# A hybrid encoder step on 8 cores: small constants awaited later, squares before distance factors, half-split weaving of VectorE's turn work, cache rows later, the last weight in eight DMAs

## Chip, cores, metric

The kernel runs on all 8 cores of one Trainium2 chip. Each core works through its own part of the sequence; no core waits for another. The metric is the device time in microseconds of the slowest core. A profile is one execution, of which the page shows the slowest core.

## What is computed

One inference step of a two-layer model on a prompt of 4 x 4096 rows and 8 short samples of 16 rows, width 1024. Layer A is a recurrent block (rms norm, input product, causal convolution of width 4, gated linear recurrence, gate, output product). Layer B is attention over a window of 128 rows and the own chunk, with 16 query heads and 2 shared key/value heads, sinks and distance factors. Cut to what matters:

```python
def a_layer(x, conv_hist, h0, norm_g, w_in, conv_w, conv_b, wa, ba, wx, bx, lam, w_out):
    u = rms_norm(x, norm_g) @ w_in
    xb, gate = u[..., :D_RNN], u[..., D_RNN:]
    xc, conv_new = causal_conv(xb, conv_hist, conv_w, conv_b)
    h, h_last = rglru(xc, h0, wa, ba, wx, bx, lam)   # r, i = sigmoid(gates); a = exp(8 r logsigmoid(lam))
    y = (h * jax.nn.silu(gate)) @ w_out              # h = a h + sqrt(1 - a^2) i x
    return x + y, conv_new, h_last
# shared_kv: k = rms_norm(heads of rms_norm(x) @ w_kv), v = the other half
# layer B: q = rms_norm(heads of rms_norm(x) @ w_in) / 8, gate = the other half of that product
#   s = q k - slope * distance;  p = exp(s - m) / (sum + exp(sink - m));  o = p v
#   x = x + (o * silu(gate)) @ w_out
```

The outputs are y of prompt and samples, the last 128 rows of keys and values (for the samples: cached rows and new ones), and the recurrence's last states.

## The kernel before, in words

Each core takes 33 tiles of x, of 128 rows, 32 of the prompt and one of a sample's 16 rows. Three tiles make a block of 384 columns, 11 blocks in all; each block has 8 chunks of 128 channels, so that layer A is 88 chunks. The program is written out by hand, engine by engine, as one loop of 106 steps in which each engine works on several chunks at once, each a few steps behind the one before: in step s PE multiplies XP for chunk s (L506), VectorE adds the taps for chunk s-1 (L903), PE the gates GR and GI for chunk s-3 (L519, L524), ACT their tanh and exp (L674 to L680), POOL products for s-4 and s-9 (L1023, L1016), VectorE the scan for s-10 (L932), POOL the gated HG for s-11 (L1046). From block 5 on PE also makes the gate product PG (L536; SG on ACT L688 and VectorE L910) and, in six of the eight steps of a block, half a tile of the output product, PW (L550). VectorE adds it to x in XR (L958, the "half-tile add") and SP stores a finished tile to x1d (L354) and loads the next x into XR (L252, tile 17's 16 rows at L249, behind a memset of XR on POOL, L1078). Semaphores alone set the order between engines; on one engine it is the order of the program.

The opening: SP loads small tables, three x tiles and the distances. ACT waits for lambda's setup (`s_dset`) and the distances, fills EAB, the distance factors, in 16 activations (L581), then makes the exponential of lambda (L583), the squares of x tiles 0 to 2 (`ssq`, L568) and their root (L574). VectorE turns the exponential into the decay constants by some 25 tiny operations (L768 to L779), waits for GAIN, takes the reciprocal (L736) and scales the three tiles (L746). SP transposes them to XNT (L240). POOL loads WinX in four parts (L981), the third and fourth behind the two gate weights, and these behind the third transpose. In step 1 VectorE waits for six small DMAs (`s_const`: key and query gains, sinks, masks, a copy of old key rows) and does seven small operations on them (L962 to L968).

The turn: layer B goes tile by tile, 18 tiles, in 21 iterations of `iteration(i)`: its front part (key/value product L457, P0 for the queries and P1 for the gate L426, squares, root, scaled queries QN L863, keys KN and KD L870 and L880) works on tile i, attention (scores L404, exp L619, PTT L1006, values, OG L819) on tile i-2, the output product (L433) on tile i-3. QN, KD, OG and the normed x go through DMA transposes, issued by SP (L325, L319, L307, L293). Iterations 0 to 2 stand between the last steps of layer A, on each engine at its own step: `S_PE` (PE: 90, 93, 97), `S_AD` (ACT and VectorE: 91, 94, 98), `S_SP` (SP: 91, 94, 98), `S_TURN` (SP, transposes of x tiles 3 and 4: 96, 101). Half-tile products run in steps 91 to 96 and 99 to 104. Iterations 3 to 20 come after the loop.

At step 89 (`S_PRO`) SP loads the cached keys and values into KOUT and VOUT and copies old value rows (L297 to L299, `s_ckv`), POOL sets KD, VA and VAC (L995 to L997), and VectorE waits for both and makes the scaled cache keys in KD (L790) and VAC (L795); SP transposes KD to K2C, which only the last tile reads. At step 98 POOL issues one DMA for the whole output weight of layer B, WoutB (L1084), float32 to bfloat16 on the way.

Of the kernel before, what the change touches and what calls it, by code (L numbers as in the profile page):

```python
# [13 lines left out]
NCH = 8  # L14
# [24 lines left out]
S_TURN = {96: 3, 101: 4}  # L39
# [7 lines left out]
def build(seq=SEQ):  # L47
# [98 lines left out]
    SGB = [sb("SGB%d" % i, [128, D]) for i in range(3)]  # L146
    X1T = [XNT[1][:, :, X0 + 128 * i:X0 + 128 * (i + 1)] for i in range(3)]
# [68 lines left out]
    def sp():  # L216
# [78 lines left out]
        def prologue():  # L295
            e.wait_ge(s_x, NG)
            e.dma_start(out=KOUT[:, :], in_=ck).then_inc(s_ckv, 16)  # L297
            e.dma_start(out=VOUT[:, :], in_=cv).then_inc(s_ckv, 16)
            e.dma_start(out=sv[0:128 - NS, :], in_=cv[NS:128, :]).then_inc(s_ckv, 16)  # L299

        def iteration(i):
# [9 lines left out]
            if f == 0:  # L311
                e.wait_ge(s_kdc, 1)
                e.dma_start_transpose(out=K2C[:, :, :, :].rearrange("p k r t -> p (k r) t"),
                                      in_=KD[:, :, :, :].rearrange("p k r t -> p (k r t)")).then_inc(s_k2c, 16)
# [24 lines left out]
        for s in range(NSTEP):  # L339
# [20 lines left out]
            if s == S_PRO:  # L360
                prologue()
# [17 lines left out]
    def pe():  # L379
# [4 lines left out]
        def iteration(i):  # L384
# [174 lines left out]
    def act():  # L559
# [17 lines left out]
        e.wait_ge(s_dset, 4)  # L577
        e.wait_ge(s_dist, 16)
# [145 lines left out]
    def dve():  # L724
# [60 lines left out]
        def prologue():  # L785
            e.wait_ge(s_x, NG)
            e.wait_ge(s_ckv, 48)
            e.wait_ge(s_kdz, 1)
            for par in range(2):
                ins = e.tensor_tensor(KD[:, :, par, par * 64:par * 64 + 64],  # L790
# [5 lines left out]

        def iteration(i):
# [62 lines left out]
            if full:  # L860
                if f >= 2:
                    e.wait_ge(s_qnt[(f - 1) % 3], 16 * ((f + 1) // 3 if (f - 1) % 3 else (f - 1) // 3))
                e.tensor_tensor(QN[:, :].rearrange("p (h d) -> p h d", d=HD), P0[:, :].rearrange("p (h d) -> p h d", d=HD),  # L863
                                R19[:, 0:16].unsqueeze(2).to_broadcast([128, 16, HD]),
                                ALU.mult)._wait_ge(s_r19, f + 1).then_inc(s_qn, 1)
            if att:
                attn(2)
            if front:
                e.wait_ge(s_kd, f)
                e.tensor_tensor(KN[:, :].rearrange("p (k d) -> p k d", k=2),  # L870
                                PM[:, 0:128].rearrange("p (k d) -> p k d", k=2),
                                R19[:, 16:18].unsqueeze(2).to_broadcast([128, 2, HD]),
                                ALU.mult)._wait_ge(s_r19, f + 1).then_inc(s_kn, 1)
                if f == 0:
                    e.wait_ge(s_k2c, 16)
                else:
                    e.wait_ge(s_k2t[(f - 1) % NAH], 16 * ((f - 1) // NAH + 1))
                e.wait_ge(s_kn, f + 1)
                for par in range(2):
                    ins = e.tensor_tensor(KD[:, :, par, par * 64:par * 64 + 64],  # L880
                                          KN[:, :].rearrange("p (k d) -> p k d", k=2),
                                          GKQ[:, :].unsqueeze(1).to_broadcast([128, 2, HD]), ALU.mult)
# [295 lines left out]
```

## Time and profile before

| | us |
|---|---|
| three runs | 906.55, 903.64, 905.7 (median 905.7) |
| the profiled execution | 905.7 |
| its span, core 1 (the slowest) | 904.7 |
| spans of the eight cores | 879.6 to 904.7 |
| PE, VectorE, ACT, POOL busy on core 1 | 637.8, 613.6, 544.1, 514.7 |
| mean granted TensorE clock, core 1 / core 4 (fastest) | 0.867 / 0.891 |

The time is that of the slowest core and holds about 1 us more than the span from its first to its last instruction. Busy time counts what an engine executes, not what it waits for; a number in brackets in a row of the timeline is the idle time of that engine just before the instruction, with what ended it.

### The profile page before, as it was taken

The numbers are of one execution on the slowest core, as the hardware profiler recorded it, in microseconds if no ns is written. First come the engines' busy times: TensorE is split into PE (matmuls) and PEld (weight loads), VectorE is DVE, ScalarE is ACT, GpSimd is POOL, SyncE is SP. The second block draws the span as 40 slices with busy tenths as digits, with TensorE's granted clock in tenths as the row PEclk, the third lists the DMA queues.
The fourth block names the chain that finished last, engine by engine and source line by source line (L and its number), as shares of the span: only waits on it lengthen the run. The fifth ranks groups of instructions, "written<-read, shape, count | busy, mean of one in ns | idle before, by whom it ended". The sixth has DMA issues, their size and how long they took to land.

```text
span 904.7 us, 13657 instructions; the slowest of 8 cores (879.6 to 904.7 us)
## 1 busy us (share of the span) xinstructions
PE 637.8 (71%) x3777; PEld 332.9 (37%) x3777; DVE 613.6 (68%) x1090; ACT 544.1 (60%) x820; POOL 514.7 (57%) x515
## 2 busy tenths in 40 slices
PE   0325465655657689999999675277888898889855
PEld 0112232222324344444445331134445454445432
DVE  2345878788788978786979734128877868868843
ACT  4335786777858676757576543116667676576440
POOL 1114878888787978575858821015454545545451
PEclk9967887887779978878889887779999999999977
DMA  7576935762441515252333313934356566654221
GB/s 151 117 86 175 175 93 141 142 137 69 106 114 39 151 54 146 94 132 93 109 126 83 108 47 102 165 98 93 95 127 131 118 122 113 123 124 81 83 65 39
DMA packets 128800, 98.74 MB, mean 109 GB/s; under 512 B 102367, under 2 KB 110455, under 8 KB 128727
## 3 DMA queue, kind: packets, MB, share of 16 engines
q1 hardware_dynamic: 119223, 87.91, 39.6%
q0 software_dynamic: 9504, 9.96, 7.5%
q8 instruction: 33, 0.54, 0.2%
q14 instruction: 40, 0.33, 0.1%
HBM read 64.67 MB, written 18.19 MB: 92 GB/s over the span
## 4 chain that ended last, share of the span: by engine, by line
PE 23%; issue 20%; ACT 17%; POOL 16%; DVE 11%; DMA 10%; SPq 2%; DVEq 0%; ACTq 0%; POOLq 0%
PE PW L550 6%; PE XP L506 4%; PE PG L536 4%; POOL TI L1016 4%; POOL PTT L1006 4%; DMA WinX<-w_in_a 3%; POOL A L1023 3%; ACT PE L619 3%; PE P L433 3%; ACT A L703 2%; POOL XCb L1034 2%; DMA QNT<-QN 2%; ACT XNK L568 2%; POOL WinB L1069 1%; PE GR L519 1%
## 5 line engine op out<-in xcount | busy, mean ns | idle before, releaser
L1006 POOL TENSOR_TENSOR PTT<-PE,EAB 128x1024 bf16<-128x1024 f32 x68 | 145.2, 2136 | 147.2 <-ACT PE L619 147.1
L506 PE MATMUL XP<-XNT,WinX 128*128 128x387 bf16 (+1 forms) x704 | 159.2, 381 | 32.4 <-DMA XNT<-XNK 31.4
L903 DVE SCALAR_TENSOR_TENSOR TI<-XP,PVT,TI 128x384 f32<-128x384 f32 (+1 forms) x264 | 154.1, 592 | 8.9 <-ACT TI L668 7.7
L519 PE MATMUL GR<-XCb,WG 128*128 128x384 bf16 (+1 forms) x176 | 50.3, 373 | 124.0 <-POOL XCb L1034 104.4
L1034 POOL CAST XCb<-TI 128x384 bf16<-128x384 f32 (+1 forms) x88 | 74.6, 847 | 110.2 <-DVE TI L903 110.0
L619 ACT ACTIVATE PE<-PS,MNEG 128x1024 f32<-128x1024 f32 x68 | 75.2, 1106 | 102.8 <-PE PS L404 102.8
L426 PE MATMUL P<-WinB,XNT 128*128 128x512 bf16 x544 | 126.9, 382 | 5.7 <-DVE XS L823 5.2
L932 DVE TENSOR_TENSOR_SCAN TI<-LA,HC,TI 128x384 f32<-128x384 f32 (+1 forms) x88 | 115.0, 1306 | 3.6 <-POOL TI L1016 3.5
L1016 POOL TENSOR_TENSOR TI<-A,TI 128x384 f32<-128x384 f32 (+1 forms) x88 | 103.4, 1174 | 24.6 <-ACT A L703 24.4
L506 PEld LDWEIGHTS XP<-XNT,WinX 128*128 128x128 bf16 x704 | 78.8, 113 | 103.8 <-issue 67.8
L668 ACT ACTIVATE TI<-XP,PVT 128x384 f32<-128x384 f32 (+1 forms) x88 | 58.2, 661 | 89.2 <-PE XP L506 76.9
L550 PE MATMUL PW<-WoutA,HG 128*128 128x512 bf16 (+1 forms) x288 | 81.4, 434 | 32.7 <-DVE XR L958 32.7
L536 PE MATMUL PG<-XNT,WinG 128*128 128x384 bf16 (+1 forms) x384 | 82.8, 369 | 14.0 <-DVE SG L910 13.6
L943 DVE SCALAR_TENSOR_TENSOR TI<-GI,TI 128x384 f32<-128x384 f32 (+1 forms) x88 | 47.6, 541 | 59.0 <-ACT GI L676 58.5
L1023 POOL TENSOR_TENSOR A<-LA 128x384 f32<-128x384 f32 (+1 forms) x88 | 83.8, 952 | 0.0
L674 ACT ACTIVATE GR<-GR,BAH 128x384 f32<-128x384 f32 (+1 forms) x88 | 48.0, 546 | 56.6 <-PE GR L519 55.9
L426 PEld LDWEIGHTS P<-WinB,XNT 128*128 128x128 bf16 x544 | 51.1, 99 | 61.3 <-issue 9.2
L819 DVE TENSOR_TENSOR OG<-TMPO,SGB 128x256 bf16<-128x256 f32 x68 | 71.2, 1047 | 2.3
L519 PEld LDWEIGHTS GR<-XCb,WG 128*128 128x128 bf16 x176 | 15.4, 105 | 150.6 <-issue 145.4
L433 PE MATMUL P<-WoutB,OGT 128*128 128x512 bf16 x272 | 67.1, 403 | 4.9 <-DMA OGT<-OG 4.9
L1046 POOL TENSOR_TENSOR HG<-TI,SG 128x384 bf16<-128x384 f32 (+1 forms) x48 | 46.5, 971 | 30.1 <-PE PW L550 25.4
L958 DVE TENSOR_TENSOR XR<-XR,PW 128x512 f32<-128x512 f32 (+1 forms) x36 | 24.6, 685 | 53.2 <-PE PW L550 53.2
(124 smaller groups left out, 1112.7 us busy)
## 6 DMA issues: line engine op xcount, KB each, us to landing
XS<-xt SPq DMA_DIRECT2D x32, 512.0 KB, 4.2
x1d<-XR SPq DMA_DIRECT2D x18, 512.0 KB, 2.7
XR<-xt SPq DMA_DIRECT2D x17, 512.0 KB, 3.8
BST<-w_in_b SPq DMA_DIRECT2D x16, 512.0 KB, 5.5
XS<-x1d SPq DMA_DIRECT2D x9, 512.0 KB, 4.5
X<-x1d SPq DMA_DIRECT2D x9, 512.0 KB, 5.0
yp<-XS SPq DMA_DIRECT2D x8, 512.0 KB, 2.9
yp<-X SPq DMA_DIRECT2D x8, 512.0 KB, 3.0
```

Source lines behind the costliest of these rows:

```text
L426: ins = e.matmul(P[:, half * 512:(half + 1) * 512], X1T[f % 3][:, kc, :], WinB[:, kc, c0 + half * 512:c0 + (half + 1) * 512], start=(kc == ...
L433: ins = e.matmul(P1[:, half * 512:(half + 1) * 512], v3(OGT)[:, kc, :], WoutB[:, kc, half * 512:(half + 1) * 512], start=(kc == 0), stop=( ...
L506: ins = e.matmul(XP[s % NXP][:, 0:n + 3], WinX[:, kc, c * 128:(c + 1) * 128], XNT[k % 2][:, kc, X0 - 3:X0 + n], start=(kc == 0), stop=(kc ...
L536: ins = e.matmul(PG[j % 2][:, 0:n], WinG[:, kc, cj * 128:(cj + 1) * 128], XNT[kj % 2][:, kc, X0:X0 + n], start=(kc == 0), stop=(kc == NCH ...
L550: ins = e.matmul(PW[0:n, :], HG[:, (8 * (kt - FULL0) + kc) % NHG, off:off + n], WoutA[:, kc, f * 512:(f + 1) * 512], start=(kc == 0), stop ...
L619: e.activation(PX[st % 2][:, :], PS[:, :], AF.Exp, bias=MNEG[:, 0:1])._wait_ge(s_sc, g + 1).then_inc(s_exp, 1)
L903: e.scalar_tensor_tensor(TI[:, g % NTI, 0:n], XP[g % NXP][:, t:t + n], PVT[:, 8 * t + cg:8 * t + cg + 1], TI[:, g % NTI, 0:n], ALU.mult, A ...
L932: ins = e.tensor_tensor_scan(t[:, 0:n], l[:, 0:n], t[:, 0:n], HC[:, cj:cj + 1], ALU.mult, ALU.add)
L1006: e.tensor_tensor(PTT[st % 2][:, :].rearrange("p (b j q) -> p b j q", b=2, j=4), PX[st % 2][:, :].rearrange("p (b j q) -> p b j q", b=2, j=4),
L1016: e.tensor_tensor(TI[:, j % NTI, 0:n], A2[:, j % NA2, 0:n], TI[:, j % NTI, 0:n], ALU.mult)._wait_ge(s_ti, j + 1).then_inc(s_b, 1)
L1023: e.tensor_tensor(A2[:, j % NA2, 0:n], LA[:, j % NLA, 0:n], LA[:, j % NLA, 0:n], ALU.mult)._wait_ge(s_ea, j + 1).then_inc(s_a2, 1)
L1034: e.tensor_copy(XCb[:, g % NXC, 0:n], TI[:, g % NTI, 0:n])._wait_ge(s_cv, 3 * g + 3).then_inc(s_xcb, 1)
```

## The change

Five edits:

1. ACT: the exponential of lambda, the three squares and the root stand ahead of the wait for the distances and the 16 activations of EAB.
2. VectorE: the wait for the six small DMAs and the seven operations on them move from step 1 to step 24.
3. VectorE: the scaled queries and keys of iterations 0 to 2 leave `iteration` and become `queries(f)` and `keys(f)`, at the end of steps 92 (keys of tile 0), 96 and 100 (queries and keys of tiles 1 and 2); the rest of these iterations stays at 91, 94 and 98. SP's transposes of x tiles 3 and 4 go from steps 96 and 101 to 97 and 102.
4. The cache rows: SP loads them in iteration 3 instead of step 89, VectorE scales them at the head of iteration 4 into KDC, a view of the old XCb buffer, and SP transposes that in iteration 5. POOL clears KDC at step 89, behind a wait for the last GI product. The first keys wait for the memset of KD instead of K2C's transpose.
5. POOL loads WoutB in eight DMAs of 128 rows, one at the end of each of steps 98 to 105 (at step 100 behind the memset of XR), and PE waits for all eight.

```diff
-S_TURN = {96: 3, 101: 4}
+S_KQ, S_TURN = {92: 0, 96: 1, 100: 2}, {97: 3, 102: 4}
+S_CST, S_WOB = 24, 98
...
+    KDC = XCb[:, :, :].rearrange("p a b -> p (a b)")[:, 0:512]
...
 # SP
-        def prologue():
-            e.wait_ge(s_x, NG)
-            e.dma_start(out=KOUT[:, :], in_=ck).then_inc(s_ckv, 16)
-            e.dma_start(out=VOUT[:, :], in_=cv).then_inc(s_ckv, 16)
-            e.dma_start(out=sv[0:128 - NS, :], in_=cv[NS:128, :]).then_inc(s_ckv, 16)
...
-            if f == 0:
+            if f == 3:
+                e.dma_start(out=KOUT[:, :], in_=ck).then_inc(s_ckv, 16)
+                e.dma_start(out=VOUT[:, :], in_=cv).then_inc(s_ckv, 16)
+                e.dma_start(out=sv[0:128 - NS, :], in_=cv[NS:128, :]).then_inc(s_ckv, 16)
+            if f == 5:
                 e.wait_ge(s_kdc, 1)
...
 # PE, iteration 4
-                    e.wait_ge(s_woutb, 16)
+                    e.wait_ge(s_woutb, 16 * NCH)
...
 # ACT
         e.wait_ge(s_dset, 4)
+        e.activation(SMALL[:, 8:16], SMALL[:, 0:8], AF.Exp, scale=-1.0)._wait_ge(s_lam, 1).then_inc(s_laexp, 1)
+        ssq(0)
+        ssq(1)
+        ssq(2)
+        root3(0)
         e.wait_ge(s_dist, 16)
         for h in range(N_HEADS):
...
-        e.activation(SMALL[:, 8:16], SMALL[:, 0:8], AF.Exp, scale=-1.0)._wait_ge(s_lam, 1).then_inc(s_laexp, 1)
-        ssq(0)
-        ssq(1)
-        ssq(2)
-        root3(0)
...
 # VectorE
+            if i == 4:
+                caches()
...
-            if full:
-                if f >= 2:
...
+            if full and i >= 3:
+                queries(f)
             if att:
                 attn(2)
-            if front:
-                e.wait_ge(s_kd, f)
...
+            if front and i >= 3:
+                keys(f)
...
-            if s == 1:
+            if s == S_CST:
                 e.wait_ge(s_const, 16 * NCONST)
...
-            if s == S_PRO:
-                prologue()
             if s in S_AD:
                 iteration(S_AD[s])
+            if s in S_KQ:
+                if S_KQ[s] >= 1:
+                    queries(S_KQ[s])
+                keys(S_KQ[s])
...
 # POOL
             e.memset(KD[:, :, :, :].rearrange("p k r t -> p (k r t)"), 0.0).then_inc(s_kdz, 1)
+            e.wait_ge(s_i, NG)
+            e.memset(KDC, 0.0).then_inc(s_kdz, 1)
...
-            if s == 98:
+            if S_WOB <= s < S_WOB + NCH:
+                kc = s - S_WOB
                 e.wait_ge(s_scan, NG)
                 e.wait_ge(s_b, NG)
-                e.dma_start(out=WoutB[:, :, :], in_=w_out_b.rearrange("(c p) n -> p c n", p=128)).then_inc(s_woutb, 16)
+                e.dma_start(out=WoutB[:, kc, :], in_=w_out_b[kc * 128:(kc + 1) * 128, :]).then_inc(s_woutb, 16)
```

`caches`, `queries` and `keys` hold the bodies of the old `prologue` and of the two removed parts of `iteration`.

## Rows read from the trace of the kernel before

**Rows 1.** Windows view, core 1, recurrent stage: stretch, length, busy (x instructions), PEclk, DMA.

```profile
90.00:500.00 410.00, 309.61 (x1451) 155.75 (x1450) 330.94 (x517) 298.89 (x485) 321.21 (x383) 0.83 0.44 111
```

**Rows 2.** Timeline, core 1, opening: start, us, engine, line, operation, [idle before <-releaser].

```profile
12.08 5.00 ACT L581 ACTIVATE EAB<-DISTM 128x256 bf16<-128x256 f32 x16
...
17.29 0.17 DVE L768 TENSOR_SCALAR SMALL<-SMALL 128x8 f32<-128x8 f32 x1 [9.09 <-ACT SMALL L583]
...
19.55 1.06 ACT L568 ACTIVATE XNK<-XS 128x1024 bf16<-128x1024 f32 x1
...
20.72 1.28 ACT L574 ACT_TABLE_LOAD   x1
...
25.08 0.18 DVE L736 RECIPROCAL RS<-SM 128x3 f32<-128x3 f32 x1 [0.26 <-DVE CH L779]
...
33.20 7.58 PE L506 MATMUL XP<-XNT,WinX 128*128 128x387 bf16 x32 [26.97 <-DMA XNT<-XNK]
...
52.61 0.22 DVE L962 TENSOR_TENSOR SMALL<-GK,GQ 128x64 f32<-128x64 f32 x1 [13.79 <-DMA sk<-ck]
...
59.96 2.23 PE L506 MATMUL XP<-XNT,WinX 128*128 128x387 bf16 x8 [0.69 <-DMA WinX<-w_in_a]
...
82.79 2.75 PE L506 MATMUL XP<-XNT,WinX 128*128 128x387 bf16 x8 [4.40 <-DMA XNT<-XNK]
```

**Rows 3.** Timeline, core 1, 509 to 546.

```profile
513.82 0.98 POOL L1046 TENSOR_TENSOR HG<-TI,SG 128x384 bf16<-128x384 f32 x1
...
515.29 1.08 DVE L790 TENSOR_TENSOR KD<-KOUT,GQ 128x128 bf16<-128x128 f32 x2 [4.96 <-DMA sv<-cv]
...
517.02 2.08 PE L536 MATMUL PG<-XNT,WinG 128*128 128x288 bf16 x8 [5.87 <-DVE SG L910]
...
528.57 1.57 PE L536 MATMUL PG<-XNT,WinG 128*128 128x288 bf16 x8 [4.26 <-DVE SG L910]
...
545.42 0.69 DVE L958 TENSOR_TENSOR XR<-XR,PW 128x512 f32<-128x512 f32 x1 [7.65 <-PE PW L550]
```

**Rows 4.** Timeline, core 1, 546 to 633.

```profile
554.70 1.23 DVE L863 TENSOR_TENSOR QN<-P,R 128x1024 bf16<-128x1024 f32 x1 [7.07 <-ACT R L600]
...
558.25 3.57 PE L550 MATMUL PW<-WoutA,HG 128*128 128x512 bf16 x8 [10.11 <-DVE XR L958]
...
564.89 0.95 POOL L1084 DMA_DIRECT2D WoutB<-w_out_b  x1
...
569.47 9.30 SPq L325 DMA_TRANSPOSE QNT<-QN  x1
...
586.76 1.23 DVE L863 TENSOR_TENSOR QN<-P,R 128x1024 bf16<-128x1024 f32 x1 [17.70 <-DMA QNT<-QN]
...
605.74 0.62 PE L404 MATMUL PS<-QNT,K 128*128 128x128 bf16 x8
...
629.71 3.62 PE L433 MATMUL P<-WoutB,OGT 128*128 128x512 bf16 x16
```

**Rows 5.** Tile views, core 1, opening: landing of three x tiles, then of GAIN.

```profile
DMA to landing us min/median/max: 6.1/11.1/12.3
...
DMA to landing us min/median/max: 16.2/16.2/16.2
```

**Rows 6.** Timeline, core 4, opening: constants, then XP of steps 4 and 8.

```profile
45.31 0.22 DVE L962 TENSOR_TENSOR SMALL<-GK,GQ 128x64 f32<-128x64 f32 x1 [6.00 <-DMA sk<-ck]
...
54.45 2.75 PE L506 MATMUL XP<-XNT,WinX 128*128 128x387 bf16 x8 [2.48 <-DMA WinX<-w_in_a]
...
78.05 2.75 PE L506 MATMUL XP<-XNT,WinX 128*128 128x387 bf16 x8 [4.94 <-DMA XNT<-XNK]
```

**Rows 7.** Tile view of WoutB, core 1.

```profile
DMA to landing us min/median/max: 20.9/20.9/20.9
```

**Rows 8.** Waits view, core 3, 125 to 180: waited for, total, times, longest.

```profile
PE XP L506 <- DMA XNT<-XNK: 13.0, 1, 13.0
```

**Rows 9.** Windows view, core 4, the recurrent stage.

```profile
90.00:500.00 410.00, 300.62 (x1497) 154.89 (x1498) 342.21 (x537) 305.04 (x499) 338.20 (x403) 0.87 0.44 116
```

More of the change, by code:

```diff
@@ L310, in iteration @@
             g = f - 1
[L311 removed]
+            if f == 3:
[3 more added lines that the diff above has]
+            if f == 5:
                 e.wait_ge(s_kdc, 1)
[L313 to L314 removed]
+                e.dma_start_transpose(out=K2C[:, :, :, :].rearrange("p k r t -> p (k r) t"), in_=KDC).then_inc(s_k2c, 16)
             if 0 <= g < NV:
@@ L795, in prologue, with queries, keys @@
             e.tensor_copy(VAC[:, :, 0:HD], VOUT[:, :].rearrange("p (k d) -> p k d", k=2))
+        def queries(f):
+            if f >= 2:
+                e.wait_ge(s_qnt[(f - 1) % 3], 16 * ((f + 1) // 3 if (f - 1) % 3 else (f - 1) // 3))
+            e.tensor_tensor(QN[:, :].rearrange("p (h d) -> p h d", d=HD), P0[:, :].rearrange("p (h d) -> p h d", d=HD),
+                            R19[:, 0:16].unsqueeze(2).to_broadcast([128, 16, HD]),
+                            ALU.mult)._wait_ge(s_r19, f + 1).then_inc(s_qn, 1)
+        def keys(f):
+            e.wait_ge(s_kd, f)
+            e.tensor_tensor(KN[:, :].rearrange("p (k d) -> p k d", k=2),
+                            PM[:, 0:128].rearrange("p (k d) -> p k d", k=2),
+                            R19[:, 16:18].unsqueeze(2).to_broadcast([128, 2, HD]),
+                            ALU.mult)._wait_ge(s_r19, f + 1).then_inc(s_kn, 1)
+            if f == 0:
+                e.wait_ge(s_kdz, 1)
+            else:
+                e.wait_ge(s_k2t[(f - 1) % NAH], 16 * ((f - 1) // NAH + 1))
+            e.wait_ge(s_kn, f + 1)
+            for par in range(2):
+                ins = e.tensor_tensor(KD[:, :, par, par * 64:par * 64 + 64],
+                                      KN[:, :].rearrange("p (k d) -> p k d", k=2),
+                                      GKQ[:, :].unsqueeze(1).to_broadcast([128, 2, HD]), ALU.mult)
+            ins.then_inc(s_kd, 1)
+            if f >= NV - 2:
+                e.tensor_tensor(KOUT[:, :].rearrange("p (k d) -> p k d", k=2),
+                                KN[:, :].rearrange("p (k d) -> p k d", k=2),
+                                GK[:, :].unsqueeze(1).to_broadcast([128, 2, HD]), ALU.mult).then_inc(s_kout, 1)
         def iteration(i):
@@ L859, in iteration @@
                 resid(1)
-            if full:
-                if f >= 2:
[L862 to L865, printed above, removed]
+            if full and i >= 3:
+                queries(f)
             if att:
                 attn(2)
-            if front:
-                e.wait_ge(s_kd, f)
[L870 to L882, printed above, removed]
-                ins.then_inc(s_kd, 1)
-                if f >= NV - 2:
-                    e.tensor_tensor(KOUT[:, :].rearrange("p (k d) -> p k d", k=2),
-                                    KN[:, :].rearrange("p (k d) -> p k d", k=2),
-                                    GK[:, :].unsqueeze(1).to_broadcast([128, 2, HD]), ALU.mult).then_inc(s_kout, 1)
+            if front and i >= 3:
+                keys(f)
             if att:
```

9 lines of the change are left out of this document (3 added, 6 removed).

## Prediction

> **What bounds the kernel now.** I first read the stage table of core 1, the slowest core [rows 1]. The recurrent stage (90 to 500 us) takes 410 us and no engine fills it: VectorE is busy 331 us, PE 310, POOL 321, ACT 299. It is a chain that goes round all engines in each step, so a delay put in once stays, and one taken out once is gained once. The attention stage (from 606 on) is another such chain. The change alters nothing that repeats in either. It alters the opening (0 to 60) and the turn from one stage to the other (510 to 606, where PE starts the first scores). So I went to the timeline of these two stretches and looked for the idle time before instructions. Opening: VectorE idles 9.09 us for the exponential of lambda, PE 26.97 us for the first transposed x, VectorE 13.79 us for the small constants [rows 2]. Turn: VectorE idles 4.96 us for the cache rows [rows 3], 7.07 for the rms factors and 17.70 for one transpose of Q, and PE 10.11 before one PW [rows 4].
>
> All times below are on core 1's clock of the profiled execution: span 904.7, reported 905.7, which is also the median of the three runs, so differences carry over one to one.
>
> **Squares ahead of the distance factors.** ACT now waits for the distances first and fills EAB; only then come the exponential of lambda and the three squares. After the change ACT has the exponential done before VectorE asks for it (VectorE was idle from 17.29 - 9.09 = 8.2 on). VectorE's chain of small operations took from 17.29 to 24.8, so 7.5 us [rows 2]; from 8.2 it ends at 15.7, no longer late. Three other things decide when RECIPROCAL (now 25.08 [rows 2]) starts: the third x tile lands at 3.4 + 12.3 = 15.7 to 16.9 (counted from the begin or the end of its issue) [rows 5], then come its square (1.06, and 0.2 to read the sum), the table load of 1.28 [rows 2] and a root of some 0.3: 18.6 to 19.8. GAIN lands at 2.6 + 16.2 = 18.8 [rows 5]. I take 19.4: 5.7 us earlier. The transposes, the first XP at 33.20, and the gate weights and WinX that POOL issues behind the third transpose follow unaltered. EAB (5.00 and a table load, 6.3 [rows 2]) then runs from 19.7 to 26 on ACT, which has nothing to do before the first XP is done (30); that covers it, and without cover it would cost all of 6.3. Bounds: 4 to 7 us gained, the upper one if x and GAIN land a little sooner. **-5.7.**
>
> **Constants awaited at step 24.** The 13.79 us of VectorE look like the prize, but what is late next is as late. The XP of step 4, at 59.96, waits 0.69 for WinX [rows 2]: that DMA does not get earlier by this edit. Core 4 is the test: there the constants came sooner (VectorE idle 6.00), and the XP of step 4, at 54.45, waited 2.48 for WinX; from there to the XP of step 8 it took 78.05 - 54.45 = 23.6 us [rows 6], against 82.79 - 59.96 = 22.8 on core 1 [rows 2]. Caught-up taps did not quicken the steps. So 0 gained here, or at most what the steps' spread lets hide, which I put at 1.3. The seven small operations (52.61 to 54.95, 2.3 us) move to step 24, beside a VectorE that is 81% busy [rows 1]: 0 to 2.3 lost. Sum -1.3 to +2.3; I take **+0.5**.
>
> **The turn.** Four waits, followed in order.
> (1) Cache rows. VectorE stands at step 89 until 515.29 and PE's PG waits 5.87 for it [rows 3]. Without this PG runs at 511.2, right behind GI, and quicker (its group took 2.08 us behind the idle time, 1.57 at 528.57 [rows 3]). Next late is HG of step 90, done at 514.80 [rows 3], with PW behind it: PW starts 7.5 earlier (514.9 for 522.4). The extra memset of POOL (some 0.5) and its wait for the last GI (511.15, where POOL comes free at 511.3) are in that.
> (2) Keys of tile 0 go behind the half-tile add of step 92. PG at 528.57 waits 4.26 for SG, which stands behind the keys, which wait for ACT's root [rows 3]. ACT's three table loads stay, and they feed the scans, so I count 3.3 of the 4.3: the add of step 94, at 545.42 [rows 3], comes at 534.6.
> (3) Queries and keys of tile 1 go behind the adds of steps 95 and 96. The factor that they need comes 8.6 us after the add of step 94 (546.1 to 554.70 [rows 3, 4]), since x1 of tile 3 is loaded, squared and summed first; this stays. But PE now has PW, add, PW (5.4 us) to do in it instead of waiting 10.11 before the first of them [rows 4]. Left is a wait of some 5 before P0 of tile 2, which starts at 545.8 for 561.6: 5.0 more.
> (4) Queries of tile 2, step 98 to step 100, and the last weight in eight DMAs. At 564.89 POOL issues all of WoutB; the transpose of Q, issued at 569.47, holds SP for 9.30 us and lands at 586.7, where VectorE's queries start [rows 4], while WoutB lands at 564.9 + 20.9 = 585.8 [rows 7]: the transpose came in only when the weight was through. VectorE idles 17.70 and, behind it, the adds and PE. Now only two eighths are out by then (steps 98 and 99): 2 x 20.9 / 8 = 5.2 us of traffic, issued at 549 to 551. The transpose, issued at about 549, lands by 557, and VectorE asks for it only at 560, after the adds of steps 99 and 100. The other six wait in POOL behind the memset of XR (which waits for the store of tile 15) and go out at 564 to 570. The load of tile 17's x goes beside them; I give it 0.3 to 2. On PE this reads: P0 of tile 2 at 545.8, its three products until 554.6 as now (8.8 us, 561.6 to 570.4), then six half tiles of 1.89 for PW and 0.87 for the wait on the add, 16.6, and 1.3 for that load: 572.5. So 17.4 more.
> The four: 7.5 + 3.3 + 5.0 + 17.4 = **-33.2**: first scores at 572.5 for 605.74. Bounds: -28 (each of the four leaves 1.3 behind) to -36.
>
> **Given back in the attention stage.** The six late eighths are through at 564 + 6 x 2.6 = 580, or 583 with the other traffic. The product that needs them starts 24.0 us behind the first scores (629.71 - 605.74 [rows 4]), so at 596.5: in time. But the x1 load, K and Q transposes of tile 2, issued 3 to 5 us behind the first scores (now 575 to 578), meet this traffic. If they come in at 583 to 586, the squares of tile 5, which ran 7 us behind the first scores, wait some 5 and the queries behind them; the next scores, at +16.5, notice part of that. 0 to 10 lost, I take **+4**. The cache rows: three more issues of SP in iteration 3, three small VectorE operations (1.3 us as at 515.29) in iteration 4, one transpose in iteration 5: 0 to 2, I take **+1**.
>
> The Trainium skill (DMA: Bandwidth & Descriptors, Queues, rings and completion order) says that each DMA engine takes turns between its queues packet by packet. By this rule the transpose of Q would have come in midway through WoutB, and the late eighths would cost nearly nothing (+1 for +4, so 869). Rows 4 and 7 show it landing behind WoutB, so I go by them.
>
> **Sum:** -5.7 + 0.5 - 33.2 + 4 + 1 = -33.4; 905.7 - 33.4 = 872.3, I say 872. Its own range is 864 to 880.
>
> **Rivals.**
> A, a wait takes the place of the one removed (chance 0.15): even two eighths hold the Q transpose, SP stands in its issue, and x1 of tile 4 and the load of tile 17 queue behind it. For it: SP did stand 9.30 us [rows 4]. Against it: the share of the traffic. Price: half of (4) and twice the give-back, 8.7 + 4: 885.
> B, the transpose of a recurrent block meets a weight DMA (0.12). On core 3 PE waited 13.0 for one XNT transpose [rows 8], which had been issued beside WoutA. The shifted start can bring this to core 0 or 1. Price 13.0: 885.
> C, the clock takes back (0.07): the recurrent stage ran at a granted 0.83 on core 1 and 0.87 on core 4, which was through it some 18 us sooner, a few of them from its opening [rows 1, 9]. If less idle PE lowers the clock further, half of that is lost again: 881 to 890.
> D, slower than before (0.04): the eight DMAs come in one after the other, each with the whole time of a small weight load. The last would land at 564 + 6 x 16; 16 is of the order of GAIN's 16.2 [rows 5], which moves as much as an eighth reads: 660 instead of 596.5, +64: 936. It decides from 11 us per eighth on, (596.5 + 33.4 - 564) / 6. Against it: WoutB, eight times as large, took only 20.9 [rows 7].
> The Trainium skill (same page, Bandwidth) asks for at least 1 MiB per DMA and fits 2.0 us plus the bytes at 436 GB/s. An estimate by it: eight of 0.5 MB take 26 us, one of 4 MB 12; added to the six late ones, the weight would be there by 584, still before 596.5, so the rule warns of D and does not bear it out.
> That the change does less than it says (only the opening: 900) gets 0.01, since the four waits stand in the trace.
>
> **How the numbers follow.** My forecast has 0.61. With A, B and C three quarters inside, 862 to 886 holds 8 in 10. A change under 0.3% (2.7 us) can't be told from none. Faster 0.94 (forecast, A, B, C and a small rest), same 0.02, slower 0.04 (D).
>
> **What would show it.** Right: RECIPROCAL near 19.4 and first XP near 27.5; the XP of step 4 still released by WinX; no VectorE wait for sv<-cv at the turn; the Q transpose of tile 1 landing in under 9 us; about 73 us from the last XP tap to the first scores, for 106. Wrong: a first XP later than 29; the steps 4 to 8 quicker than 22 us (then the constants had mattered); a wait over 5 us of VectorE for Q or of PE for WoutB.

## The result and the profile after

The changed kernel takes 870.2 us (median of 4 runs, 866.8 to 872.8) beside 904.7 us for the kernel before in the same series (903.6 to 906.6): ratio 0.9614, 95% interval 0.9573 to 0.9656. Predicted were 872, with 864 to 880 for the forecast's own case. The total came out as forecast. Two of its terms were too large, and the time on which it was built held an accident; both show only when all eight cores are read. Some kernels below had one to three executions in a slower state, longer on one die at a lower clock: every median and ratio is of the other executions.

The profiled execution after took 872.8 us; its slowest core is core 5, with a span of 871.7. Its opening, in the timeline, in the columns of [rows 2]:

```profile
6.71 0.21 ACT L575 ACTIVATE SMALL<-SMALL 128x8 f32<-128x8 f32 x1 [3.56 <-DVEq L760]
...
16.30 1.06 ACT L565 ACTIVATE XNK<-XS 128x1024 bf16<-128x1024 f32 x1 [1.59 <-DMA XS<-xt]
...
19.09 0.17 DVE L733 RECIPROCAL RS<-SM 128x3 f32<-128x3 f32 x1 [3.89 <-ACT SM L571]
...
20.37 5.01 ACT L583 ACTIVATE EAB<-DISTM 128x256 bf16<-128x256 f32 x16
...
27.22 7.55 PE L503 MATMUL XP<-XNT,WinX 128*128 128x387 bf16 x32 [21.68 <-DMA XNT<-XNK]
...
54.33 0.80 PE L516 MATMUL GR<-XCb,WG 128*128 128x384 bf16 x2 [19.55 <-DMA WG<-wgx]
...
56.91 2.75 PE L503 MATMUL XP<-XNT,WinX 128*128 128x387 bf16 x8 [1.14 <-DMA WinX<-w_in_a]
```

and from its tile view the landing of the third part of WinX, for which step 4 waits:

```profile
DMA to landing us min/median/max: 27.5/27.5/27.5
```

RECIPROCAL at 19.09 and the first XP at 27.22 stand where the forecast put them (19.4 and 27.5), 6.0 us earlier than on core 1 in [rows 2]. But core 5 is the earliest of the eight: as a mean the first XP comes at 28.2 for 33.1, 4.8 us earlier (core 1: 28.49 for 33.20). And the XP of step 4 comes at 56.91 for 59.96, so half of the gain is gone thirty microseconds later: the weights landed less early than the x. The turn, in the timeline of core 5 (answers to [rows 3, 4]):

```profile
513.26 1.89 PE L547 MATMUL PW<-WoutA,HG 128*128 128x512 bf16 x8 [1.54 <-POOL HG L1054]
...
532.59 0.69 DVE L962 TENSOR_TENSOR XR<-XR,PW 128x512 f32<-128x512 f32 x1 [6.47 <-PE PW L547]
...
543.46 1.23 DVE L796 TENSOR_TENSOR QN<-P,R 128x1024 bf16<-128x1024 f32 x1 [4.53 <-ACT R L597]
...
544.83 6.35 PE L423 MATMUL P<-WinB,XNT 128*128 128x512 bf16 x16 [6.62 <-DVE QN L796]
...
547.23 1.17 POOL L1093 DMA_DIRECT2D WoutB<-w_out_b  x2
...
547.99 1.46 SPq L324 DMA_TRANSPOSE QNT<-QN  x1
...
560.64 1.22 DVE L796 TENSOR_TENSOR QN<-P,R 128x1024 bf16<-128x1024 f32 x1
...
564.43 3.17 POOL L1093 DMA_DIRECT2D WoutB<-w_out_b  x6
...
570.95 0.62 PE L401 MATMUL PS<-QNT,K 128*128 128x128 bf16 x8
...
597.83 3.62 PE L430 MATMUL P<-WoutB,OGT 128*128 128x512 bf16 x16
```

and from the tile view the landing of this transpose of Q:

```profile
DMA to landing us min/median/max: 10.9/10.9/10.9
```

No wait for the cache rows is left. The transpose of Q, which held SP for 9.30 us, holds it for 1.46, and VectorE's queries at 560.64 have no idle time before them (17.70 in [rows 4]). The transpose lands at 558.9, 0.5 us behind the second of the two eighths that left before it (558.4), and 1.7 us before VectorE asks for it. On the eight cores it took 8.0 to 10.9 us, on five of them more than the 9 named as the mark. HG of step 90 is what comes late in place of PG, as written. From the last tap of the recurrent stage to the first scores it is 73.8 us here, for 105.9 on core 1 before. (By the tap of a chunk this text means the first one, which ACT makes, `TI<-XP,PVT`; there are 88.)

Then the recurrent stage of core 5, which the change should have left alone. First, from core 5's timeline, POOL's weight DMA and the third x transpose of block 3, with PE's wait for it:

```profile
149.77 0.95 POOL L1082 DMA_DIRECT2D WoutA<-w_out_a  x1
...
150.81 1.22 SPq L242 DMA_TRANSPOSE XNT<-XNK  x1
...
170.88 2.75 PE L503 MATMUL XP<-XNT,WinX 128*128 128x387 bf16 x8 [13.76 <-DMA XNT<-XNK]
```

and from its tile views the landing times of this transpose (the last number of the first line) and of the weight:

```profile
DMA to landing us min/median/max: 4.7/5.1/19.7
...
DMA to landing us min/median/max: 20.5/20.5/20.5
```

The same two issues on core 6, in its timeline, and then the landing of its transposes:

```profile
149.62 0.95 POOL L1082 DMA_DIRECT2D WoutA<-w_out_a  x1
...
149.51 1.24 SPq L242 DMA_TRANSPOSE XNT<-XNK  x1
```

```profile
DMA to landing us min/median/max: 4.1/4.2/7.5
```

That is rival B's mechanism, on the core that ended last. The transpose that is issued 1.0 us behind WoutA lands with WoutA (150.8 + 19.7 = 170.5, 149.8 + 20.5 = 170.3); the one issued 0.1 ahead of it lands in 7.5. But 0.1 us ahead is not safe. Core 1, timeline, then the landing of its transposes and of WoutA:

```profile
150.71 0.95 POOL L1082 DMA_DIRECT2D WoutA<-w_out_a  x1
...
150.62 2.27 SPq L242 DMA_TRANSPOSE XNT<-XNK  x1
```

```profile
DMA to landing us min/median/max: 4.6/5.3/18.5
...
DMA to landing us min/median/max: 26.7/26.7/26.7
```

Nine of the kernels profiled for this text issue WoutA at step 20, which makes 72 such meetings. The 15 transposes that were issued 0.28 us or more behind WoutA took 17.9 to 20.6 us and landed within 0.3 us of it, all of them. Of the 57 issued between 0.2 us ahead and 0.22 behind, 34 took 6.7 to 9.1 us and 23 took 10.0 to 18.8; what decides among these stays open. Steps 17 to 25 (first tap to first tap) take 51.5 to 54.2 us on cores 1, 3, 5 and 7, 45.6 on core 2 and 40.1 to 40.3 on the other three; before, 52.7 and 53.2 on cores 3 and 5 alone.

Nor was core 1 before what I took it for. The windows view over 300 to 460 us, core 1 before, then core 2 before, then core 5 after (length, busy PE, PEld, DVE, ACT, POOL, granted clock, DMA share, GB/s):

```profile
300.00:460.00 160.00, 145.38 (x675) 72.91 (x675) 128.13 (x195) 109.68 (x181) 119.41 (x145) 0.80 0.39 111
...
300.00:460.00 160.00, 136.37 (x740) 73.09 (x740) 139.27 (x218) 120.97 (x200) 130.48 (x157) 0.96 0.41 121
```

```profile
300.00:460.00 160.00, 138.24 (x729) 72.98 (x730) 142.85 (x212) 118.39 (x199) 133.86 (x159) 0.94 0.42 118
```

At 0.80, core 1 did 675 matmuls where core 2 did 740. Steps 33 to 88 took 298 to 299 us on cores 0 and 1 and 282.4 to 285.6 on the six others. In no profile of an experiment does any core exceed 287 in them. So core 1's 904.7 held 14 us that came with the lower clock, and core 5's 871.7 holds 13.8 us of a late transpose. (Core 3 before, with the late transpose and a clock of 0.93 in this window, ended at 901.6.)

Means over the eight cores, read off the timelines of each profiled execution: time of the ninth tap, which ends the opening; turn (last tap to first scores); attention (first scores to the end):

| kernel | ninth tap | turn | attention | cores over 45 us in steps 17-25 |
|---|---|---|---|---|
| before | 85.0 | 103.7 | 297.8 | 2 |
| after | 81.9 | 72.0 | 300.4 | 5 |
| difference | -3.1 | -31.7 | +2.6 | |
| forecast | -5.7 | -33.2 | +5 | |

### The profile page after: what moved, and what is told of

Its sections match the earlier page's. It is cut to its first block, busy times and chain, and to the rows that moved or that the text cites. A ratio compares the mean times of both kernels' runs of the same rounds, so it can differ in the third digit from the quotient of the medians.

```text
span 871.7 us, 13678 instructions; the slowest of 8 cores (852.6 to 871.7 us)
## 1 busy us (share of the span) xinstructions
PE 619.3 (71%) x3777; PEld 325.5 (37%) x3777; DVE 616.7 (71%) x1090; ACT 543.6 (62%) x820; POOL 522.7 (60%) x523
## 3 DMA queue, kind: packets, MB, share of 16 engines
q1 hardware_dynamic: 119223, 87.91, 41.8%
## 4 chain that ended last, share of the span: by engine, by line
issue 22%; PE 21%; POOL 18%; ACT 15%; DMA 12%; DVE 10%; SPq 1%; POOLq 0%; DVEq 0%; ACTq 0%
POOL TI L1024 5%; PE PW L547 5%; POOL A L1031 4%; DMA XNT<-XNK 4%; PE P L423 3%; PE XP L503 3%; DMA WG<-wgx 3%; PE P L430 3%; PE PG L533 3%; ACT PE L616 2%; POOL XCb L1042 2%; ACT A L700 2%; DMA OGT<-OG 2%; POOL HG L1054 2%; DVE SS L863 2%
## 5 line engine op out<-in xcount | busy, mean ns | idle before, releaser
L503 PE MATMUL XP<-XNT,WinX 128*128 128x387 bf16 (+1 forms) x704 | 156.2, 376 | 41.6 <-DMA XNT<-XNK 40.3
L423 PE MATMUL P<-WinB,XNT 128*128 128x512 bf16 x544 | 129.6, 388 | 11.8 <-DVE QN L796 6.6
L936 DVE TENSOR_TENSOR_SCAN TI<-LA,HC,TI 128x384 f32<-128x384 f32 (+1 forms) x88 | 118.4, 1346 | 3.5 <-POOL TI L1024 3.5
L1024 POOL TENSOR_TENSOR TI<-A,TI 128x384 f32<-128x384 f32 (+1 forms) x88 | 105.3, 1197 | 22.8 <-ACT A L700 22.7
L533 PE MATMUL PG<-XNT,WinG 128*128 128x384 bf16 (+1 forms) x384 | 75.2, 343 | 6.6 <-DVE SG L914 6.3
L547 PE MATMUL PW<-WoutA,HG 128*128 128x512 bf16 (+1 forms) x288 | 68.0, 379 | 8.6 <-DVE XR L962 7.1
L401 PE MATMUL PS<-QNT,K 128*128 128x128 bf16 x528 | 41.8, 223 | 28.7 <-ACT PE L616 27.8
L677 ACT ACTIVATE LA<-GR,CH 128x384 f32<-128x384 f32 (+1 forms) x88 | 58.7, 667 | 0.0
```

The lines of the kernel that those rows point to most:

```text
L423: ins = e.matmul(P[:, half * 512:(half + 1) * 512], X1T[f % 3][:, kc, :], WinB[:, kc, c0 + half * 512:c0 + (half + 1) * 512], start=(kc == ...
L503: ins = e.matmul(XP[s % NXP][:, 0:n + 3], WinX[:, kc, c * 128:(c + 1) * 128], XNT[k % 2][:, kc, X0 - 3:X0 + n], start=(kc == 0), stop=(kc ...
L533: ins = e.matmul(PG[j % 2][:, 0:n], WinG[:, kc, cj * 128:(cj + 1) * 128], XNT[kj % 2][:, kc, X0:X0 + n], start=(kc == 0), stop=(kc == NCH ...
L547: ins = e.matmul(PW[0:n, :], HG[:, (8 * (kt - FULL0) + kc) % NHG, off:off + n], WoutA[:, kc, f * 512:(f + 1) * 512], start=(kc == 0), stop ...
L936: ins = e.tensor_tensor_scan(t[:, 0:n], l[:, 0:n], t[:, 0:n], HC[:, cj:cj + 1], ALU.mult, ALU.add)
L1024: e.tensor_tensor(TI[:, j % NTI, 0:n], A2[:, j % NA2, 0:n], TI[:, j % NTI, 0:n], ALU.mult)._wait_ge(s_ti, j + 1).then_inc(s_b, 1)
```

## The experiments

**First series, from the kernel after.** Is the gain of term (4) that of the eighths or of the place of the weight, and is the late block transpose WoutA's doing? e_wob1 issues WoutB whole at step 98, e_wob101 whole behind the memset of XR:

```diff
-            if S_WOB <= s < S_WOB + NCH:
-                kc = s - S_WOB
+            if s == 98:                      # e_wob101: s == 101
...
-                e.dma_start(out=WoutB[:, kc, :], in_=w_out_b[kc * 128:(kc + 1) * 128, :]).then_inc(s_woutb, 16)
+                e.dma_start(out=WoutB[:, :, :], in_=w_out_b.rearrange("(c p) n -> p c n", p=128)).then_inc(s_woutb, 16)
```

> The changed kernel with WoutB again in one DMA at step 98. My theory: the Q transpose of tile 1 waits until the whole weight is through (it lands 15 to 18 us after its issue, for about 9 in eighths), VectorE's queries at step 100 stand some 8 to 12 us, and the stretch from the last XP tap to the first scores grows from 71 to 74 us to 80 to 85; nothing is given back in iteration 3, so 1 to 3 us come back there: 876 to 882 in all. Rival (the DMA engines share evenly, the transpose comes in midway, and the half-split alone took the gain): the stretch stays within 75 us and the time at 868 to 872.

Measured: 873.9 us (ratio 0.9690, 0.9639 to 0.9740), turn 80.4 (+8.4), attention 297.5 (-2.8). The two stages are as expected, the time is 2 us below its 876 to 882. Three cores are over 45 us in steps 17 to 25 here, for five in the kernel after, so in this series the stage times say more than the total. Timeline of core 6, then from its tile views the landing of the transpose and of WoutB:

```profile
530.83 0.95 POOL L1092 DMA_DIRECT2D WoutB<-w_out_b  x1
...
532.12 7.32 SPq L324 DMA_TRANSPOSE QNT<-QN  x1
...
553.48 1.22 DVE L796 TENSOR_TENSOR QN<-P,R 128x1024 bf16<-128x1024 f32 x1 [10.58 <-DMA QNT<-QN]
```

```profile
DMA to landing us min/median/max: 21.3/21.3/21.3
...
DMA to landing us min/median/max: 22.2/22.2/22.2
```

Core 6 is the extreme. Core 1, timeline and landing of the transpose:

```profile
564.94 1.22 DVE L796 TENSOR_TENSOR QN<-P,R 128x1024 bf16<-128x1024 f32 x1 [6.46 <-DMA QNT<-QN]
```

```profile
DMA to landing us min/median/max: 18.1/18.1/18.1
```

532.1 + 21.3 = 553.4, and 530.8 + 22.2 = 553.0: the transpose again lands when the weight does, and so it is on all eight cores, 0.2 to 0.4 us behind it. On the seven others the transpose takes 16.7 to 18.5 us, VectorE waits 4.8 to 6.7 us (8 to 12 were expected), and SP's issue takes 1.3 to 1.8 us and not 7.32. So a late transpose need not hold SP. In e_halves below, with WoutB whole, SP's issue takes 1.3 to 1.9 us as well: the 9.30 of [rows 4] went with the moved queries and not with the eighths. Against WoutB whole at this place the eighths are worth 8.4 us in the turn and give 2.8 back.

> The changed kernel with WoutB in one DMA at step 101, behind the memset of XR, so that only its place changes against one DMA at step 98. My theory: what helps is the place, not the eighths. The two early eighths are gone from the Q transpose, the rest meets the same iteration as now: 866 to 872, the stretch 70 to 73 us, the output product of iteration 4 not waiting for WoutB (20 us after an issue some 8 us ahead of the first scores, needed 24 behind them). Rival (small pieces let the transposes in between): the transposes of iteration 3 land as late as WoutB, and iteration 3 is 5 or more us longer than now, 875 or more.

Measured: 869.8 us (0.9679, 0.9636 to 0.9722), turn 70.8 to 72.2, attention 305.0 (+4.6). The theory was right on the turn: a later place alone clears it. The rival was right on iteration 3, if not on its 875 us: the meeting has only moved there. Only two cores are over 45 us in steps 17 to 25, so the total again says less than the stages. Waits of VectorE in the attention's first iterations, core 0 (on the eight cores 4.1 to 8.5 us; in the kernel after 1.4 to 4.5):

```profile
DVE QN L796 <- ACT R L597: 6.4, 1, 6.4
```

Nor do the eighths let a transpose in between them. In the kernel after, the transpose of x tile 4 is issued when most of the six late ones are out; core 5, timeline and landing:

```profile
566.84 1.43 SPq L295 DMA_TRANSPOSE XNT<-XNK  x1
```

```profile
DMA to landing us min/median/max: 11.9/11.9/11.9
```

It lands at 578.7, 1.1 us behind the last eighth (577.6), and on all eight cores 0.3 to 1.1 behind it, after 11.4 to 14.1 us; in e_wob101 it takes 14.6 to 19.2. So place and size both matter: only two eighths are ahead of the transpose of Q of tile 1, and the six behind the memset are through sooner than the whole weight.

The next two leave the turn alone and move WoutA, to step 23 or, as eighths, to steps 24 to 31:

```diff
-            if s == 20:
+            if s == 23:
                 e.dma_start(out=WoutA[:, :, :], in_=w_out_a.rearrange("(c p) n -> p c n", p=128)).then_inc(s_wouta, 16)
```

> The changed kernel with the whole WoutA load at step 23 instead of step 20 (POOL), which is behind the three x transposes of block 3 and ahead of those of block 4. My theory: the 11 to 14 us by which five of eight cores are longer between the 17th and the 25th tap are a transpose that is issued just behind WoutA and lands with it. Then no core has it: every core takes 39 to 41 us for these eight steps, the spans of all cores lie in 850 to 858, and the time falls to 854 to 860. Rival (HBM contention, or any load of 4 MB costs this in some core): the long stretch moves to another eight steps and the time stays at 866 to 873.

Measured: **858.9 us** (856.8 to 860.0; 0.9534, 0.9503 to 0.9564). Steps 17 to 25 take 38.6 to 40.2 us on every core. WoutA leaves at 159.10 on core 5 and no wait of PE for an x transpose is left in 125 to 185 us; its largest there:

```profile
PE GR L516 <- POOL XCb L1042: 21.7, 6, 5.1
PE GR L516 <- ACT LA L677: 3.1, 2, 3.0
```

> The changed kernel with WoutA in eight DMAs, one a step from step 24 on. The first four lie between the transposes of blocks 3 and 4, the last four among those of block 4. My theory: a transpose behind one eighth waits at most some 3 us, which the block's slack hides, and the time is that of the whole load at step 23: 854 to 860. Rival: an eighth in front of a transpose costs as much as the whole did: one or several cores show 5 us or more in the steps 25 to 33, 862 to 870.

Measured: 860.0 us (0.9550, 0.9528 to 0.9571), steps 25 to 33 at 39.8 to 41.5 for 38.7 to 39.8. Both confirm that this meeting is what costs the 11 to 14 us. Here the whole DMA at a free place is as good as eight small ones.

**Second series, from the kernel before: each edit alone** (the constants follow in the third). The diffs are the hunks of the change itself; e_open is the moved EAB loop, e_halves the new order of queries and keys, e_cache the cache rows with their buffer KDC, e_wob8 the eighths from step 98 on.

> The kernel before with the first edit alone (squares and root ahead of the distance factors). My theory after the comparison: the first tap comes 5 us earlier, the 9th only some 3 us (85.0 to 82 in the mean of the cores), as the weight DMAs set the steps between; everything later as before: 9th to 17th tap 36.6, turn 101 to 107 us, attention stage 296 to 300. 896 to 903. Rival of the forecast: the whole 5.7 us arrive at the 9th tap (79.3) and 895 or less. A second rival, that this edit changes the clock of cores 0 and 1 in the recurrent stage: with it no core takes more than 287 us from the 33rd to the 88th tap, without it two do (298).

Measured: 902.5 us (0.9971, 0.9940 to 1.0002), which in the time is not told apart from none; the stages show it. First tap at 31.3 for 35.8 (-4.5), ninth tap at 81.7 for 85.0 (-3.3). Turn and attention as before. Steps 17 to 25 are over 45 us on five cores for two, but that is not shown to be this edit's doing: the four other profiles below that have the old opening and WoutA at step 20 have three to five such cores. On core 3 the last thing that RECIPROCAL waits for is the gain, and the XP of step 4 waits for its weight:

```profile
20.16 0.18 DVE L736 RECIPROCAL RS<-SM 128x3 f32<-128x3 f32 x1 [6.34 <-DMA GAIN<-anorm]
...
56.12 2.75 PE L506 MATMUL XP<-XNT,WinX 128*128 128x387 bf16 x8 [1.75 <-DMA WinX<-w_in_a]
```

> The kernel before with the third edit alone: queries and keys of the first three iterations behind the half-tile adds, the cache rows at step 89, WoutB in one DMA at step 98. My theory: of the turn's 104 us go 3 at the keys of tile 0, 5 at tile 1 and, at tile 2, the part of the 17.7 us of waiting that two half tiles now fill, 8 to 10: 86 to 89 us left, 884 to 891 in all. Rival (the gain came from the DMAs alone, the weaving only moves waits): 97 or more, 895 or more.

Measured: 884.7 us (0.9790, 0.9730 to 0.9850), turn 86.9 (-16.9), attention 296.5 to 298.9: as expected, with WoutB still whole and the transpose of Q still landing after 16.2 to 19.0 us.

> The kernel before with the fourth edit alone: cache rows loaded in iteration 3 and scaled in iteration 4. My theory: the turn loses 5 to 7.5 us (97 to 99 for 104), the attention stage gains at most 2: 894 to 902. Rival (the tail of the turn hangs on SP and DMAs, not on VectorE at step 89, so the time is waited for at tile 1 or 2 instead): turn unchanged within 1.5 us, 899 to 905.

Measured: 898.8 us (0.9921, 0.9888 to 0.9954), turn 96.8 (-6.9), attention 295.6 to 300.8: the theory, with the turn at the upper end of its gain.

> The kernel before with the fifth edit alone: WoutB in eight DMAs from step 98 on. Here VectorE asks for the Q transpose of tile 1 inside iteration 2, ahead of the half tiles. My theory: it lands 8 to 10 us after its issue for 17, so VectorE's wait falls from 14 to 18 us to 5 to 8: turn 94 to 96 us for 104, attention stage 2 to 3 us longer, 892 to 899. Rival (a transpose waits for whatever software DMA is under way, small or large, and POOL feeds the next eighth in time): the wait stays over 12 us and the time at 899 or more.

Measured: 900.3 us (0.9945, 0.9907 to 0.9983), turn 96.2 (-7.5), attention 301.8 (+4.0). The transpose of Q of tile 1 lands in 6.0 to 8.2 us, and VectorE no longer waits for it but for ACT's root, 6.6 to 9.4 us. That is the theory's mechanism; the time is 1 us above its range, as the attention stage gives back more than the 2 to 3 expected.

In the turn the parts add up: 16.9 + 6.9 + 7.5 = 31.3, for 31.7 together. So close a sum is in part luck: in four profiles with the old turn (the kernel before, e_open, e_cst, b_woa23) its mean is 102.7 to 105.7.

**Third series.** The constants alone; WoutA moved in the kernel before; and, from e_woa23, the opening's weights earlier:

```diff
-        e.wait_ge(s_xnt[2], 16)          # e_wg: behind the two WG; e_wgall: left out
         e.dma_start(out=WG[:, 0, :, :], in_=wga.rearrange("(c p) n -> p c n", p=128)).then_inc(s_wg, 16)
         e.dma_start(out=WG[:, 1, :, :], in_=wgx.rearrange("(c p) n -> p c n", p=128)).then_inc(s_wg, 16)
+        e.wait_ge(s_xnt[2], 16)          # e_wg alone
         load_winx(2)
         load_winx(3)
```

> The kernel before with the constants edit alone (VectorE waits for the small constants at step 24 instead of step 1). My theory: no gain and no loss that can be measured, since the input product of step 4 still waits for its weights, which this edit leaves alone: the ninth tap at 85.0 as a mean over the cores (84 to 86), steps 25 to 33 at 39.5 to 40.5 for 39.0 to 39.7, time within 3 us of before (903 +- 3). Rival (the 13.8 us of VectorE idling were a bound): ninth tap at 80 to 82 and 3 to 5 us less in all. Other rival (the seven small operations at step 24 lie on the path): steps 25 to 33 longer by 2.3.

Measured: 901.2 us (0.9966, 0.9927 to 1.0005). Ninth tap 86.0, steps 25 to 33 at 38.7 to 39.8. No gain from the 13.79 us of idle VectorE, no loss from its seven operations at step 24: both rivals fall. In the kernel after, VectorE's wait did not even go; it became one for the root of the next x tiles, from core 5's timeline:

```profile
58.59 0.17 DVE L733 RECIPROCAL RS<-SM 128x3 f32<-128x3 f32 x1 [22.87 <-ACT SM L571]
```

> The kernel before with one thing changed: WoutA is issued at step 23 instead of step 20. It sizes how much of the time of the kernel before was the meeting of the third transpose of block 3 with WoutA. Theory 1 (this meeting and nothing else sets the slowest core in most executions; the two cores of the profile that ran the main stage 14 us longer at a lower clock were an accident): steps 17 to 25 at 39 to 41 on all cores, the slowest core at 884 to 890, so 14 to 19 us less than before. Theory 2 (the lower clock on some core is common in this kernel, and sets the slowest core whatever the weight does): the same 39 to 41 in steps 17 to 25, but 898 to 903, within 5 us of before, with one or two cores at 297 to 299 in steps 33 to 88. In between would say that both take turns.

Measured: 894.6 us (892.9 to 895.3; 0.9892, 0.9839 to 0.9945), steps 17 to 25 at 39.2 to 40.2 and steps 33 to 88 at 282.3 to 284.1 on all cores. It falls between the two theories. Its mechanism is the first: with the meeting gone no core ran long. But its cores still spread from 883.5 to 893.3, by the opening (ninth tap 85.2 to 87.7) and by a turn of 102.3 on one core and 105.5 to 107.2 on seven, so the slowest one ends later than I had allowed. The meeting cost the kernel before 1.1%, about 10 us, and cost the kernel after 0.9614 - 0.9534 = 0.8%, about 7 us by ratios (11 by the medians, whose companions differ by 4). The two nearly cancel in the difference.

> The kernel after with WoutA at step 23 (858.9) and, in the opening, the two DMAs of the gate weights issued at once, ahead of POOL's wait for the third x transpose; WinX parts 3 and 4 stay behind that wait. Theory (the weights, not the squares, set the opening from step 3 on, which is why the squares' edit gave 3.1 and not 5.7): the first GR no longer waits (36 to 40 for 54.3), WinX parts 3 and 4 land 8 to 12 us sooner, the ninth tap comes at 75 to 79 instead of 81.9, the time is 3 to 6 us lower, 853 to 856. The x transposes may land with the gate weights: then the first tap is at 33 to 36 instead of 31, and that is in the range. Rival (the steps' own length sets the opening): ninth tap at 81 to 83, time 858 to 860.

Measured: 857.4 us (0.9481, 0.9430 to 0.9532). First tap at 35.0 to 38.1, ninth tap at 78.9 as a mean, for 81.8 in e_woa23. The ninth tap is inside its 75 to 79; the time, 1.4 lower (5 by the ratios, whose intervals overlap), misses its 853 to 856 and is not told apart from e_woa23. Timeline of core 6: the gate weights are there, and now WinX is not.

```profile
35.35 7.24 PE L503 MATMUL XP<-XNT,WinX 128*128 128x387 bf16 x32 [29.87 <-DMA XNT<-XNK]
...
43.76 0.49 PE L516 MATMUL GR<-XCb,WG 128*128 128x384 bf16 x2 [1.16 <-POOL XCb L1042]
...
55.32 2.75 PE L503 MATMUL XP<-XNT,WinX 128*128 128x387 bf16 x8 [10.75 <-DMA WinX<-w_in_a]
```

> As the run before it in this series, but both gate weights and WinX parts 3 and 4 are issued at once, without any wait for the x transposes: four DMAs of a weight are then out when the three transposes of x are issued. Theory (a transpose that is issued behind such a DMA lands with it, as the third transpose of block 3 did behind WoutA): the transposes land only with the last of the four, at 40 to 48, first product at 40 to 48 for 27.2, ninth tap at 82 to 90, time 859 to 866: slower than with the wait or equal to it, and slower than the run with the gate weights alone. Rival (the queues share by packets): transposes land by 30 to 33, ninth tap at 73 to 77, time 850 to 854.

Measured: **854.7 us** (0.9457, 0.9379 to 0.9535). The late transposes came as expected, and the sum was wrong. Core 1, timeline, then, from its tile views, the landing times of the three transposes of x and of the four parts of WinX:

```profile
5.80 1.80 POOL L987 DMA_DIRECT2D WinX<-w_in_a  x2
...
41.82 5.51 PE L503 MATMUL XP<-XNT,WinX 128*128 128x387 bf16 x24 [36.69 <-DMA XNT<-XNK]
...
50.87 1.48 PE L503 MATMUL XP<-XNT,WinX 128*128 128x387 bf16 x8
```

```profile
DMA to landing us min/median/max: 11.8/11.9/14.0
...
DMA to landing us min/median/max: 17.3/26.1/34.5
```

The transposes are late, as expected (3.1 to 3.6 us in e_woa23). The third lands at 41.5, when the last weight is in (issued at 6.7, 34.5 later is 41.2); the first lands 7 us before that. The first product starts at 41.8 for 27 to 30. But from the first tap to the ninth it then takes 32.6 us on average, for 50.5 in e_woa23 (81.8 less a first tap of 31.3), since no input product waits for a weight any more. I had kept too much of the old pace, and got 82 to 90 for a ninth tap that came at 77.4. The Trainium skill (DMA: Bandwidth & Descriptors, Queues, rings and completion order) has each DMA engine alternate between its queues by packets. The trace agrees with that here at most in part: the first transpose did come in ahead of the last weight, but after 11.8 us for 3.3. Behind WoutA and WoutB the trace disagrees: the transposes landed with the whole weight, after 19.7 and 21.3 us. The time is nearly the rival's (850 to 854 expected), by the other road.

## Why the prediction was right, and where not

**Squares first, -5.7.** Measured -3.1 in the change, -3.3 alone. Two steps of this term failed. The first is small: RECIPROCAL came 4.9 us earlier as a mean, first XP 4.8, as the gain and the third x tile, which now set it, landed later than the rows of core 1 had them (core 1: GAIN after 17.6 us, 16.2 before); on core 2 the first XP, at 29.93, was past the 29 named as a sign of being wrong. The second is the sentence that the gate weights and WinX "follow unaltered". They follow in their issue, not in their landing. The third part of WinX was issued 4.8 us earlier as a mean, but took 25.3 us from issue to landing for 23.7 before (27.5 on core 5), and all eight cores wait for it at step 4. What made it slower no run tells. The same rows had been used rightly one paragraph on, against the constants: I should have asked the same of this edit.

**Constants, +0.5.** Right, alone and together: no gain because WinX sets step 4, no cost at step 24. The steps 4 to 8 took 80.31 - 56.91 = 23.4 us on core 5 and at least 22.9 on every core, no quicker than the 22 named as the mark.

**The turn, -33.2.** Measured -31.7. Term (1), cache rows, 7.5: 6.9. Terms (2) and (3), with the part of (4) that comes from moving the queries: the halves alone gave 16.9. The eighths gave 7.5 on the kernel before and 8.4 against e_wob1; so (2) to (4), put at 25.7, measured 24.4 to 25.3. In rows: the add of step 94 stands 35.5 us behind the last tap on core 5, for 45.6 on core 1 before (-10.1 for 10.8), P0 of tile 2 47.7 for 61.8 (-14.1 for 15.8), the first scores 73.8 for 105.9. So 0.7 is missing in (1) and (2), and another 1.0 in (3), where the factor of tile 1 comes 10.2 us behind the end of the add of step 94 (533.3 to 543.46), not the 8.6 that I took as fixed. From P0 of tile 2 to the scores it was 26.1, forecast 26.7. In (4) a step came out otherwise and cost nothing: the transpose of Q, put at 8 us, took 10.9 on core 5, with the two eighths and not beside them. VectorE asked for it 1.7 us after it was in, at 560.64 for the 560 forecast.

**Given back, +4 and +1.** Measured +2.6 for the change. The eighths alone cost +4.0, on the kernel before, and +2.8 against e_wob1; the cache rows show nothing beside the spread of the cores. The give-back came where it was expected, in iteration 3, whose transposes land only with the last eighth; WoutB issued whole at the late place costs +7.2.

**Rival B, 0.12.** Under-rated, and priced against a wrong base. It happened: on four cores in full and one in part, and set the slowest core. I had treated it as a misfortune that cores 0 and 1 had escaped. But in each of the nine profiles with WoutA at step 20 two to five cores of eight are over 45 us in steps 17 to 25, so the slowest core is nearly always a hit one. What made the forecast come out is that the kernel before pays nearly the same, as b_woa23 showed; the forecast did not know that, and this part of its hit is luck. In the profiled execution before, 14 us with a lower clock stood in its place on core 1. With WoutA moved in both kernels the ratio goes from 0.9892 to 0.9534, 3.6%, some 32 us; the sum said 33.4. Mean spans say the same: 888.0 to 853.6, -34.4.

**Rivals A, C and D.** A's first half happened, the transpose of Q was held by the two eighths, but its price did not: on no core did VectorE wait for it, and its longest wait for Q in iteration 3, beside the six late eighths, was 2.2 us. D did not happen: the six late eighths landed after 4.1 to 10.6 us on core 5 and at most 13.0 on any core, the last of them 13.2 us behind the issue of the first, and P<-WoutB at 597.83 did not wait for them. The prediction's estimate of 12 us for the whole weight, by the fit of the Trainium skill (DMA: Bandwidth & Descriptors, Anatomy of one DMA), was too low: it took 17.6 to 20.9 in the kernel before. C had it the wrong way round: the lower clock of core 1 was in the kernel before, in steps 33 to 88, and did not follow the edits; no profile with one edit alone, whichever it was, has it. What started it stays open; it is in one of fourteen profiled executions, and no run tests it.

## What to carry to other kernels

When one engine's idle time is removed, look up what the next instruction of every engine waits for, and ask whether that transfer moves as well; a transfer that is only issued earlier may land later after its issue. On several cores read the stage times of all of them before using the slowest one as the clock: its excess over the others may be a chance that the next execution gives to another. And keep a weight load of several megabytes out of the few microseconds ahead of a small transpose: moving one line by three steps was worth a fifth to a third of this whole change (7 us by ratios, 11 by medians).

## What the runs showed of the hardware

A DMA transpose from SP that is issued 0.28 to 1.3 us behind a large POOL DMA lands with it: after 17.9 to 20.6 us behind WoutA, 16.7 to 21.3 behind WoutB in e_wob1, against 3.1 to 5.3 for the three of the opening and the two ahead of WoutA in the kernel after. Issued within 0.2 us of WoutA it took anything from 6.7 to 18.8. With the weight in eighths (4 to 13 us each) a transpose lands about when the eighths issued before it are through: after 8.0 to 10.9 us behind two of them, after 11.4 to 14.1 among six. How the queues arrive at this order no run tells.

Behind four such DMAs it was 10.6 to 16.8 us, and still the kernel was the fastest of all: a transpose that is late once, while nothing else could run at full pace, costs less than a weight that is late at each step. The kernel with WoutA at step 23 and the four weight DMAs of the opening issued at once beats both kernels of this case, 854.7 us for 870.2 and 904.7; its distance from e_woa23 (858.9) is within the intervals.
